# One list of weights in 18 places of 8 KB, issued by one queue, in a decoder layer on eight cores

## The edit

All weights stand in one list: `STREAM` now has 24 loads "ff" between xo and down. The ring and the FFN slots become 18 places of 8 KB. The first 6 are the old ring. 12 more open as the tiles that lie there are done with; each belongs to one load of the list (`FRESH`), which waits for that tile's last use. Every other load takes the place that was given out longest ago and waits for its use. SP issues all of it, in the list's order; GpSimd keeps the memory, the norm gains and the own rows. The FFN's weights are cut anew: per row block k one load of gate (1024 columns of each half), one of up, and one of 0.75 MB with the remaining 384 columns of both; so the matmuls have 512, 512 and 384 columns, into banks 3, 4, 5 (gate) and 0, 1, 2 (up). Silu and product are done in three pieces instead of four. Buffers of the second half (the norm's, the attention's, silu's and product's) move to make room.

```diff
+NRING = 6
+FRESH = {("gb", 3): 6, ("mix", 3): 7, ("xq", 0): 8, ("xq", 1): 9, ("xq", 2): 10, ("xq", 3): 11, ("xk", 0): 12, ("xk", 1): 13,
+         ("xk", 2): 14, ("xk", 3): 15, ("ff", 8): 16, ("ff", 9): 17}
+def slots_in_order():
+    slot, before, oldest = [], [], 0
+    for n, load in enumerate(STREAM):
+        if n < NRING or load in FRESH:
+            slot.append(n if n < NRING else FRESH[load])
+            before.append(None)
+        else:
+            slot.append(slot[oldest])
+            before.append(oldest)
+            oldest += 1
+    return slot, before, [slot[:n].count(slot[n]) + 1 for n in range(len(STREAM))]
...
+        SLOT_AT = [RT + 8 * n for n in range(NRING)] + [BT + 8, BT + 16, BT, GT + 32, GT + 16, GT + 24, XT + 8, XT + 16,
+                                                        AT + 8, AT + 16, GT, GT + 8]
...
             def load(n):
-                if n >= NRING:
-                    name, i = STREAM[n - NRING]
-                    if name == "win":
-                        sp.wait_ge(w_lo, 2 * i + 2)
+                name, i = STREAM[n]
+                if BEFORE[n] is not None:
+                    old, old_i = STREAM[BEFORE[n]]
+                    if old == "win":
+                        sp.wait_ge(w_lo, 2 * old_i + 2)
                     else:
-                        sp.wait_ge(ring_used, used(name, i))
-                if n > N_RING_STREAM:
-                    sp.wait_ge(ffn_used, 4 * (n - N_RING_STREAM))
...
+            loads(("win", 2), ("gb", 3))
+            sp.wait_ge(v_tps, H)
+            loads(("gb", 3), ("mix", 3))
+            sp.wait_ge(vs_ps, 2)
+            load(PLACE["mix", 3])
+            sp.wait_ge(kq_ps, 1)
+            load(PLACE["xq", 0])
+            sp.wait_ge(wt_ps, H)
+            load(PLACE["xq", 1])
+            sp.wait_ge(st_ps, R - 1)
+            load(PLACE["xq", 2])
+            sp.wait_ge(v_ps, R)
+            loads(("xq", 3), ("xk", 2))
+            sp.wait_ge(pt_ps, 4)
+            load(PLACE["xk", 2])
+            sp.wait_ge(ob_ps, 1)
+            loads(("xk", 3), ("ff", 8))
+            sp.wait_ge(s_ps, 6)
+            load(PLACE["ff", 8])
+            sp.wait_ge(pm_ps, 4)
+            loads(("ff", 9), ("down", 0))
+            for j in range(JF):
+                load(PLACE["down", j])
...
             for k in range(KD):
+                x = xnT[:, k % 4, k // 4, :]
+                for i in range(3):
+                    if 3 * k + i in (0, 2):
+                        wait_turned(TURN_N2, (3 * k + i) // 2)
+                    w = ring_wait("ff", 3 * k + i)
+                    if i < 2:
+                        for b in range(2):
+                            for hf in range(2):
+                                last = mm(pb[FF_BANK[i][b]][head(hf, T), :], x, w[:, 1024 * b + 512 * hf:1024 * b + 512 * hf + 512],
+                                          start=k == 0, stop=k == KD - 1)
+                    else:
+                        for u in range(2):
+                            for hf in range(2):
+                                last = mm(pb[FF_BANK[u][2]][head(hf, T), 0:FB[2]], x,
+                                          w[:, 768 * u + 384 * hf:768 * u + 384 * hf + 384], start=k == 0, stop=k == KD - 1)
+                    last.then_inc(ring_used, 1)
...
-            for b in range(4):
-                act.wait_ge(ffn_used, N_FF - 3 + b // 2)
-                act.activation(silu_t[:, head(b, FQ)], pb[4 + b][:, 0:FQ], ACT.Silu).then_inc(ff_silu, 1)
+            for b in range(3):
+                act.wait_ge(ring_used, used("ff", 3 * KD - 3 + b // 2 * 2))
+                act.activation(silu_t[:, FA[b]:FA[b] + FB[b]], pb[FF_BANK[0][b]][:, 0:FB[b]], ACT.Silu).then_inc(ff_silu, 1)
```

More of the change, by code:

```diff
@@ L348, in load, with loads @@
             def load(n):
-                if n >= NRING:
-                    name, i = STREAM[n - NRING]
-                    if name == "win":
-                        sp.wait_ge(w_lo, 2 * i + 2)
-                    else:
-                        sp.wait_ge(ring_used, used(name, i))
-                if n > N_RING_STREAM:
-                    sp.wait_ge(ffn_used, 4 * (n - N_RING_STREAM))
-                src = stream[n] if n < N_RING_STREAM else ffn_down[n - N_RING_STREAM]
-                sp.dma_start(ring[:, n % NRING, :], src).then_inc(ring_loaded[n % NRING], 16)
-            sp.dma_start(ring[:, 0, 0:D], stream[0][:, 0:D]).then_inc(first_loaded, 16)
+                name, i = STREAM[n]
[3 more added lines that the diff above has]
+                        sp.wait_ge(w_lo, 2 * old_i + 2)
+                    else:
+                        sp.wait_ge(ring_used, used(old, old_i))
+                if name == "ff":
+                    src = ffn_main[i // 3 * 2 + i % 3] if i % 3 < 2 else ffn_rest[i // 3]
+                else:
+                    src = ffn_down[i] if name == "down" else stream[n]
+                sp.dma_start(slots[SLOT[n]][:, 0:src.shape[-1]], src).then_inc(slot_loaded[SLOT[n]], 16)
+            def loads(first, end):
+                for n in range(PLACE[first], PLACE[end]):
+                    load(n)
+            sp.dma_start(slots[0][:, 0:D], stream[0][:, 0:D]).then_inc(first_loaded, 16)
             sp.dma_start(abg_w[:, :, :], w_abg).then_inc(abg_loaded, 16)
@@ L940, in _ @@
             for j in range(JF):
[L941 to L946 removed]
+                w = ring_wait("down", j)
                 if j % 4 == 0:
@@ L1595, in _ @@
             norm(2, pb[6])
-            for b in range(4):
-                dve.wait_ge(ffn_used, N_FF - 1 + b // 2)
+            for b in range(3):
+                dve.wait_ge(ring_used, used("ff", 3 * KD - 2 + b // 2))
                 dve.wait_ge(ff_silu, b + 1)
-                dve.tensor_tensor(hH[:, head(b, FQ)], silu_t[:, head(b, FQ)], pb[b][:, 0:FQ], ALU.mult).then_inc(ff_done, 1)
-            dve.wait_ge(ring_used, used("down", N_DOWN - 1))
+                own = slice(FA[b], FA[b] + FB[b])
+                dve.tensor_tensor(hH[:, own], silu_t[:, own], pb[FF_BANK[1][b]][:, 0:FB[b]], ALU.mult).then_inc(ff_done, 1)
+            dve.wait_ge(ring_used, used("down", JF - 1))
             norm(3, pb[7])
```

142 lines of the change are left out of this document (44 added, 98 removed).

## The program it belongs to

```python
proj = x @ w_in                       # one projection feeds both mixers and their gates
y_a = gated_delta_net(conv_silu(q, k, v), decay, beta) @ w_up_gdn      # 4 heads of 128, chunks of 64
y_b = nsa_attention(rope(q_n), compressed / selected / window keys) @ w_up_nsa
y = (sigmoid(gate_a) * y_a + sigmoid(gate_b) * y_b) @ w_mix_out
x = layer_norm(2 ** 0.25 * x + y)
x = layer_norm(2 ** 0.25 * x + cross_attention(x, mem, xa_wq, xa_wk, xa_wv, xa_wo))   # 256 memory tokens
x = layer_norm(2 ** 0.25 * x + (silu(x @ w_gate) * (x @ w_up)) @ w_down)              # D_FF = 2816
```

## The kernel as it stood

| | us |
|---|---|
| median of 3 runs (380.91 to 382.79) | 380.97 |
| span of the profiled execution, core 1, the slowest of 8 | 378.0 |
| spans of the 8 cores | 368.4 to 378.0 |
| TensorE matmuls busy | 337.2 (89%) |
| VectorE, ScalarE, GpSimd busy | 163.5, 112.0, 60.3 |
| moved by DMA | 94.54 MB, mean 250 GB/s |
| time of packets on SP's queue / GpSimd's queue, share of 16 engines | 49.6% / 25.7% |

### Its profile

How to read it: one execution, slowest core, us unless ns; L and a number is a source line. 1 busy time by engine, 2 the same in 40 slices (tenths; PEclk the granted TensorE clock), 3 DMA queues, 4 the chain that set the end, 5 groups by cost and what they waited for, 6 DMA issues and landing times.

```text
span 378.0 us, 5077 instructions; the slowest of 8 cores (368.4 to 378.0 us)
## 1 busy us (share of the span) xinstructions
PE 337.2 (89%) x2117; PEld 207.2 (55%) x2117; DVE 163.5 (43%) x338; ACT 112.0 (30%) x206; POOL 60.3 (16%) x67
## 2 busy tenths in 40 slices
PE   5799899999999999999999987659999899577994
PEld 4468666666666758877898332216773444122431
DVE  0708899985842957878882511000120300000103
ACT  2522528465652037622533001221302200001300
POOL 0023522222224020230202002000002142100000
PEclk9699999999999999999999999986999999978999
DMA  7779971766291849919693999999829999999910
GB/s 161 220 262 274 339 283 38 298 217 223 98 307 45 311 141 302 324 67 270 257 309 104 309 328 336 337 328 346 318 68 294 333 329 322 354 330 343 367 83 29
DMA packets 16810, 94.54 MB, mean 250 GB/s; under 512 B 3041, under 2 KB 3666, under 8 KB 8722
## 3 DMA queue, kind: packets, MB, share of 16 engines
q1 hardware_dynamic: 10802, 61.96, 49.6%
q0 software_dynamic: 5984, 32.25, 25.7%
HBM read 93.93 MB, written 0.26 MB: 249 GB/s over the span
## 4 chain that ended last, share of the span: by engine, by line
PE 58%; DMA 22%; DVE 8%; SPq 6%; ACT 3%; POOL 1%; issue 1%; DVEq 0%
DMA ring<-stream 13%; DMA ffn<-ffn_in 9%; PE banks L481 9%; PE banks L471 5%; PE banks L951 5%; PE banks L931 5%; PE banks L473 5%; PE banks L472 5%; SPq L366 2%; PE banks L867 2%; PE banks L883 2%; PE banks L913 2%; PE banks L741 1%; DVE Xinv L1501 1%; POOL wlo L387 1%
## 5 line engine op out<-in xcount | busy, mean ns | idle before, releaser
L931 PE MATMUL banks<-ffn,xnT 128*64 128x352 f32 x256 | 43.1, 491 | 10.3 <-DMA ffn<-ffn_in 10.2
L471 PE MATMUL banks<-xh,wlo 128*128 128x512 f32 x112 | 46.2, 412 | 6.4 <-DVE xl L1229 5.1
L473 PE MATMUL banks<-xh,whi 128*128 128x512 f32 x112 | 44.7, 399 | 0.0
L387 POOL TENSOR_TENSOR wlo<-ring,whi 128x1024 fp32r<-128x1024 f32 x12 | 30.3, 2524 | 90.3 <-ACT whi L973 90.3
L472 PE MATMUL banks<-xl,whi 128*128 128x512 f32 x112 | 44.7, 399 | 0.0
L931 PEld LDWEIGHTS banks<-ffn,xnT 128*64 128x64 f32 x256 | 18.5, 144 | 34.5 <-issue 17.8
L406 POOL DMA_DIRECT2D ffn<-ffn_in x32 | 16.8, 528 | 118.8 <-PE banks L913 49.8
L471 PEld LDWEIGHTS banks<-xh,wlo 128*128 128x128 f32 x112 | 21.4, 191 | 15.2 <-DVE wlo L1223 4.7
L1258 DVE SCALAR_TENSOR_TENSOR kvT<-pads,vecT,kvT 128x512 f32<-128x512 f32 x24 | 26.2, 1093 | 0.9
L1601 DVE TENSOR_TENSOR hH<-silu_t,banks 128x352 f32<-128x352 f32 x4 | 1.9, 517 | 53.0 <-PE banks L931 53.0
L473 PEld LDWEIGHTS banks<-xh,whi 128*128 128x128 f32 x112 | 21.6, 193 | 4.9
(11 more groups left out here) (323 smaller groups left out, 550.1 us busy)
## 6 DMA issues: line engine op xcount, KB each, us to landing
ring<-stream SPq DMA_DIRECT2D x48, 1024.0 KB, 12.8
ffn<-ffn_in POOLq DMA_DIRECT2D x32, 704.0 KB, 15.2
ring<-ffn_down SPq DMA_DIRECT2D x6, 1024.0 KB, 12.6
down<-ffn_down POOLq DMA_DIRECT2D x5, 1024.0 KB, 35.0
xraw<-xT SPq DMA_DIRECT2D x2, 768.0 KB, 11.5
cst<-table SPq DMA_DIRECT2D x1, 1036.5 KB, 10.9
ring<-stream SPq DMA_DIRECT2D x2, 512.0 KB, 9.9
mT<-memT POOLq DMA_DIRECT2D x1, 1024.0 KB, 13.5
```

Of the source, the lines that this page charges most:

```text
L387: pool.tensor_tensor(wlo[:, n % 2, :], ring[:, at, (n % 2) * KD * P:(n % 2 + 1) * KD * P], whi[:, n % 2, :].bitcast(F32), ALU.subtract).th ...
L471: mm(ps, wlo[:, n % 2, c], xh[:, k, :], start=k == 0, stop=False)
L473: last = mm(ps, whi[:, n % 2, c], xh[:, k, :], start=False, stop=k == KD - 1)
L931: last = mm(pb[4 - 4 * u + 2 * quarter + b][head(hf, T), 0:FQ], xnT[:, k % 4, k // 4, :], ffn_slots[n % NFF][:, hf, head(b, FQ)], start=k ...
```

## Expected

After 202 us the time was taken as bytes over 332 GB/s plus dry queue and tail. From span 378.0: -7.4 dry, -(9.5 - 1.9) tail, -1 to -3 start, +0.9 clock; span 360, plus 3.0 gives 363 us, range 357.5 to 371.

## Measured

Faster: a run takes 4.3% less time than it did.

The changed kernel takes **363.48 us** (median of 4 runs, 363.18 to 363.83), the kernel before took 380.94 beside it (4 runs): a ratio of 0.957, 95% interval 0.953 to 0.962. The forecast was 363, from 357.5 to 371. Later, beside the experiments, the kernel before ran at 377.7 to 378.5 (36 more runs) and the changed one at 360.72: 0.956 [0.953, 0.959]. The gain is 17 us either way.

What follows compares the result with a forecast made beforehand.

Steps and rivals of the forecast that it cites:

- The dry stretch: In the memory attention, 274.4 to about 285 us, the load queue runs dry; mending it gains 7.4 us.
- The tail: Down projection work left after the last weight lands shrinks from 9.5 to 1.9 us.
- the other reckoning: Last weight lands at 351.2 us, then one load's matmuls, norm and store: span 359.0 to 360.8, taken as 359.9.
- the clock term: In the down stage, TensorE's clock partly low for the last load's eight matmuls, between 1.94 and 3.68 us: +0.9 us.
- the earlier start: After the recurrence, the flow of loads starts at 199.7 instead of 202.6 us: -1 to -3 us.
- The rate: After 202 us, weights move at 332 GB/s while the queues are full; 46 loads take 145.3 us.
- The rival of 367.5 to 374: Down stage held by TensorE's low clock, 3.68 us a load: 367.5 us for seven or eight loads, 374 for eleven; chance 0.10.
- My 3.0: The median of the runs, 380.97, lies 3.0 us above the profiled span, so span 360 becomes 363 us.
- The openings: Every place in the list opens 8 us or more before the queue needs it, so the queue never runs dry.
- The rival of the queue that is dry all the same (370): An opening comes late or a place is bound to the wrong stage, giving back 7.4 us: 370; chance 0.08.
- The rival of the slow queue: After 200 us, SP's single queue is slower than two: no gain at 294 GB/s, 386 us at 284; slower, chance 0.04.
- The cover: TensorE may be up to 7.7 us late at its last stage (351.2 - 343.5) at no cost.

Runs made afterwards that it cites:

- hold_dry: The changed kernel with FFN loads from number 5 on held until the end of "xv", putting a dry stretch back: 372.42 us, ratio 0.987.
- places_12: The changed kernel with 12 places instead of 18, the last six that open left out: 371.66 us, ratio 0.981.
- extra_5us: The changed kernel with 12 useless matmuls (5.45 us) put between the FFN and the down stage: 362.39 us, ratio 0.957.
- before_order: The kernel before with only the down loads reordered, to come in order behind the FFN's loads: 372.85 us, ratio 0.989.
- two_queues: The changed kernel with every second FFN and down load issued through GpSimd's queue instead of SP's: 363.24 us, ratio 0.964.
- mixed_tail: The changed kernel with the old order at the end, last FFN loads and down loads in turn: 380.17 us, ratio 1.011.

## Review

### Why the prediction was right, and where it wasn't

**What bounds the kernel: right.** After the recurrence the time is bytes over rate. hold_dry and places_12 show it (12.3 us of transfers missing and 9.2 more time; 10 missing and 9.3 to 9.8 more), and extra_5us shows that TensorE's work isn't the bound.

**The dry stretch goes: right; its price is not measured by itself.** I took 7.4 us from one window. The stretch is gone in the changed kernel. The 9.2 us of hold_dry are the price of a longer stretch, and the 9.6 from before_order to two_queues are that of the old stretch and a new one.

**The tail goes: right in the changed kernel, not alone.** I took 9.5 - 1.9 = 7.6 us. What follows the last landing went from 15.5 to 7.9 us on the slowest cores, which is that. But the two losses were costed as if they were independent, and they are not: on the kernel before, the order alone gives 4.9 us, as early down loads were also what kept the queue full at the FFN's start, and ordering them opens a dry stretch of 3.5 us there. Part of the tail's price is only had together with the new places. The sum, 15.0, lies near the 14.5 of that set.

**The addition: wrong by a term.** -7.4, -7.6, -1 to -3 and +0.9 are 15.1 to 17.1, not 16 to 18, so these terms give a span of 360.9 to 362.9. The 360 came from the other reckoning, by the last landing. The measured 362.1 lies inside the corrected sum, 15.9 below 378.0, but partly by luck: the clock term was not there, and neither, on the slowest core, was the earlier start (xq 2 issued at 205.1, against 202.6 for the FFN loads of the kernel before).

**The schedule, by steps.** On the slowest core: xq 2 issued at 205.1 (predicted 199.7), memory scores at 251.3 (246.5), FFN from 288.0 (283.3), ready for the down stage at 328.64 (324.5), last landing 354.17 (351.2), span 362.1 (359.0 to 360.8). The differences shrink from 5.4 to some 2 us on the way, and they all come from the first: I put the recurrence's end of core 1 of the profiled run into the sum, which was the slowest there. With the stage behind it now nearly equal on all cores, the slowest is the one that begins last. Over the 8 cores that end has not moved (mean 199.0 before, 199.2 after), but its spread of 195.0 to 205.1 now goes whole into the time. Where TensorE stood still, it is the first 60 us (waits of 7.1 and 2.7 us on core 3; on core 2 of 4.4 and none).

**The rate: 337, predicted 332.** The 46 binary MB behind xq 2 take 142.7 us instead of 145.3, 2.6 us less. It is 335 over 215 to 345 us and 378 at the end, once the neighbour core is done. It hides half of the late start.

**The clock: the term of +0.9 was not there.** I took the mean of 1.94 and 3.68 us because a like-paced stretch had shown 0.57. On core 3 all groups of the down stage that wait take 1.94, at a clock of 1.00, behind waits of 0.5 to 1.7 us. So do those of six other cores, behind waits of 0.2 to 1.8. Core 7 has one that didn't: two loads' groups in 5.48 us, with the clock at 0.65 over 342.7 to 346 us.

```profile
342.75 5.48 PE L952 MATMUL banks<-slot,hT 128*64 128x512 f32 x16 [1.94 <-DMA slot<-ffn_down]
```

The low groups shown of before and of mixed_tail stood behind waits of 3.3 and of 3.9 to 6.3; one of before that waited 3.01 us, at 327.68, still ran at full clock, so the length of the one wait does not settle it. The Trainium skill, page "TensorE: Matmul & The Clock Gate", section "HAM oscillation — how this bites in real kernels", says of a kernel in which each group of matmuls is shorter than the wait for its next data that every group starts cold. The traces agree with it: waits of 0.2 to 1.9 us, none longer than the 1.94 us of work, left all groups but one warm, and in mixed_tail four groups of 2.83 to 3.68 us behind waits of 3.9 to 6.3 ran cold. The rival of 367.5 to 374 falls with it on the slowest core.

**From the span to the median: 1.7, not 3.0.** The time is 1.7 to 1.8 us above the slowest core's span in every run of the changed kernel, and at most 2.0 in any run. My 3.0 compared one profiled execution with other executions. Spans of the kernel before vary by some us from run to run (medians of 381 and then 377.7), and the one that was profiled is among the longer: its mean span is 374.4, that of later runs 370.7 to 370.9. What made that execution longer stays open: there is no other trace of the kernel before.

**The openings: right.** No wait for weights between 200 and 334 us and no slice of DMA under 9. places_12 shows what the last six places are worth: 9.5 us. The rival of the queue that is dry all the same (370) is what this kernel shows, with the fewer places; with 18 it falls. The rival of the slow queue falls by the rate in two_queues.

**The cover: 7.7 us said, 8.6 by the trace, 9 to 10 by experiment.** My 7.7 counted to the last landing; the last group's 1.94 us come on top, since a stage that is itself the bound has them inside its 18.9.

So 363 was hit with a start 5 us too early on one side, and a rate too low, a clock term and an offset too high on the other: 5.4 - 2.6 - 0.9 - 1.3 = +0.6, which is about the 0.5 between 363 and 363.48. That these errors cancel is luck.

### What to carry to other kernels

When weights bind the late part of a kernel, count bytes over the measured rate and look for just two things: time in which the queue is dry, and work that is left after the last byte. Load in order of use, on one list, with enough places that an opening always comes before the queue runs out; order without places gave 5 us, places without order lost 2.5, both together gave 14.5. And once every core is paced alike, the slowest core is the one that starts the stage last, so read the start of that core before more is tuned at the end.

### What the runs showed of the hardware

- **A core gets more once its neighbour is done.** Core 2 has its last landing at 344.2; core 3 then moves 378 GB/s over 345 to 354 us, its last landing included, where 335 was the rate of 215 to 345. In the middle of it, on core 3:

```profile
346.50:349.00 2.50, 1.94 (x8) 0.48 (x8) 0.00 (x0) 0.00 (x0) 0.00 (x0) 1.00 1.02 433
```

Core 4 moved 305 GB/s over 344 to 346.5 us, when core 3 already had 426, and 433 over 349 to 351.5, after its own neighbour's (core 5's) last landing at 348.7. So it is the neighbour that counts. The last two down loads are used 2.45 us apart on core 3 (351.76 and 354.21), where 3.1 is what a load takes at 335. The Trainium skill, page "Perfetto Trace Analysis", section "Roofline", says that a core alone can pull more than its share in a pair; the trace agrees with its 433.
- **Issuing becomes slow when the queue is deep.** SP issues a load in 0.33 us while few are outstanding, and still did over 205 to 300 us, with 6 to 26 us from issue to landing. From 301 us on it took 0.33 to 4.7 us each, by the tile's view on core 3 (duration ns min/median/max, then issue to landing in us):

```profile
L363 SPq DMA_DIRECT2D slot<-ffn_down x10: 328/2430/4675, 301.1 to 323.2; - x10
...
DMA to landing us min/median/max: 27.8/31.0/32.9
```

A load then lands 31 us after its issue, which at 3.1 us a load means, as an estimate, that ten are outstanding. It is the depth of the one queue: in two_queues the last 5 down loads of SP land 35 to 40 us after their issue, but half of the loads ahead are on the other queue, and each is issued in 0.33 us (core 5, from 300.6 us on). Here it costs nothing, as SP has nothing else to do. It would cost if a load that is needed at once, or a store, stood behind them.
- **The broadcast of the positions is long to issue.** This one row, spread over all partitions, holds SP for 9.05 us (7.2 to 10.4 over the kernels), at the start, when every load counts:

```profile
L375 SPq DMA_DIRECT2D posi<-pos x1: 9053/9053/9053, 7.8 to 7.8; - x1
```

What the first 60 us would give without it was not tried.
